# An expert layer's rows added onto a sum in DRAM, and a float32 output projection made of three passes over high and low parts

## The edit

The router's tile step writes a pair per chosen slot, the token's id and its weight, into a table that begins with pad ids past the tokens. `sum_dram` is zeroed while the projection runs. The pairs of block 0 are loaded alone, those of all others in one load of three DMAs; per block GpSimd copies a block's pairs into small tiles. The outputs are scaled by their weight as they leave PSUM, and GpSimd adds them onto `sum_dram` at the token's row by two indirect DMAs. Behind the last block the sum is read, multiplied by `g2` and added to `x1`. In the projection `w_out` and `y` are split into high and low parts (float32r), and each float32 matmul becomes three passes. The splits of `w_out` stand in the last mixer tile on ScalarE and VectorE. The load of the experts' biases, of the second half of block 0's weights, and ScalarE's first casts of weights stand later.

```diff
-        h2_dram = nc.dram_tensor("h2_dram", [T, D], F32, kind="Internal").ap()
-        slot_dram = nc.dram_tensor("slot_dram", [TABLE, 1], I32, kind="Internal").ap()
-        rows_dram = nc.dram_tensor("rows_dram", [SLOTS, D], F32, kind="Internal").ap()
+        h2_dram = nc.dram_tensor("h2_dram", [T + CAP, D], F32, kind="Internal").ap()
+        slot_dram = nc.dram_tensor("slot_dram", [TABLE, 2], I32, kind="Internal").ap()
+        sum_dram = nc.dram_tensor("sum_dram", [T + CAP, D], F32, kind="Internal").ap()
...
-            sp.dma_start(w_o[:], a["w_out"][0].rearrange("(k p) n -> p k n", p=P)).then_inc(rt_loaded, 16)
+            sp.dma_start(w_o[:], a["w_out"][0].rearrange("(k p) n -> p k n", p=P)).then_inc(wo_loaded, 16)
...
+            n_blocks = sp.value_load(blocks[0:1, 0:1], min_val=NE, max_val=NE + MAXOV)
+            last = sp.value_load(blocks[0:1, 2:3], min_val=NE - 1, max_val=NE + MAXOV - 1)
+            pair = lambda d, i: d[2 * i * P:2 * (i + 1) * P, :].rearrange("(a p) d -> p a d", p=P)
+            sp.wait_ge(chunk_done, last * NCH + NHI)
+            apart(sp)
+            for i in range(NT // 2):
+                sp.dma_start(res[i][:], pair(x1_dram, i)).then_inc(res_loaded, 16)
+            sp.wait_ge(chunk_done, n_blocks * NCH)
+            apart(sp)
+            sp.wait_ge(rows_added, n_blocks * 32)
+            apart(sp)
+            for i in range(NT // 2):
+                sp.dma_start(sums[i][:], pair(sum_dram, i)).then_inc(sums_loaded[i], 16)
+            for t in range(NT):
+                sp.wait_ge(added, 2 * t + 2)
+                sp.dma_start(out[0][t * P:(t + 1) * P, :], res[t // 2][:, t % 2, :]).then_inc(out_stored, 16)
+            sp.wait_ge(out_stored, 16 * (NT + NT))
...
+            def low_y(t, s):
+
+                pool.wait_ge(y_hi, split_base + t + 1)
+                nc.gpsimd.tensor_tensor(y_low[s][:], y_in[s][:], y_high[s][:].bitcast(F32), ALU.subtract).then_inc(y_lo, 1)
...
+            pool.wait_ge(y_stored, 16 * NT)
             nc.gpsimd.memset(zero_i[:], 0).then_inc(table_zero, 1)
-            pool.wait_ge(table_zero, 1)
-            table = slot_dram.rearrange("(p n) a -> p (n a)", p=P)
-            pool.dma_start(table[0:CH, :], zero_i[0:CH, :]).then_inc(table_cleared, 16)
-            pool.dma_start(table[CH:, :], zero_i[CH:, :]).then_inc(table_written, 16)
-            pool.wait_ge(table_cleared, 16)
-            pool.wait_ge(table_written, 16)
+            nc.gpsimd.memset(blank[:], 0.0).then_inc(table_zero, 1)
+            pool.wait_ge(table_zero, 2)
+            nc.gpsimd.tensor_copy(zero_i[:, :, 0], cst("pad")).then_inc(table_zero, 1)
+            pool.wait_ge(table_zero, 3)
+            pool.dma_start(slot_dram.rearrange("(p n) a -> p (n a)", p=P),
+                           zero_i[:].rearrange("p n a -> p (n a)")).then_inc(table_cleared, 16)
+            pool.dma_start(sum_dram.rearrange("(p n) d -> p n d", p=CH),
+                           blank[:].unsqueeze(1).broadcast_to([CH, (T + CAP) // CH, D])).then_inc(table_cleared, 16)
+            pool.dma_start(h2_dram[T:, :].rearrange("(p n) d -> p n d", p=CH),
+                           blank[:].unsqueeze(1).broadcast_to([CH, CAP // CH, D])).then_inc(table_cleared, 16)
...
                 for k in range(TOPK):
                     nc.gpsimd.indirect_dma_start(slot_dram, bass.IndirectOffsetOnAxis(now_i[:, t, k:k + 1], 0),
-                                                 token_i[:, t:t + 1], None).then_inc(table_written, 16)
+                                                 entry[:, t, k, :], None).then_inc(table_written, 16)
...
+                if t == 2:
+                    pool.wait_ge(table_cleared, 16 * 3)
                 place(t - 2)
+                if t + 2 < NT:
+                    low_y(t + 2, t % 2)
             for t in range(NT - 2, NT):
...
-            def load_ids(b):
-
-                wait(pool, x_gathered, b * 32)
-                pool.dma_start(slot_ids[:, 0:1], slot_dram[bass.ds(b * CAP, P), :]).then_inc(ids_loaded, 16)
-                pool.dma_start(slot_ids[0:CAP2, 1:2], slot_dram[bass.ds(b * CAP + P, CAP2), :]).then_inc(ids_loaded, 16)
+            def load_ids(blocks_of, n):
+
+                src = slot_dram[blocks_of * CAP:(blocks_of + n) * CAP, :].rearrange("(b c) a -> c b a", c=CAP)
+                dst = ids_all[:, blocks_of:blocks_of + n]
+                pool.dma_start(dst[:, :, 0, :], src[0:P]).then_inc(ids_loaded, 16)
+                for half in range(2):
+                    pool.dma_start(dst[half * CAP2:(half + 1) * CAP2, :, 1, :], src[P:CAP]).then_inc(ids_loaded, 16)
...
+            def ids_to_next(b):
+
+                wait(pool, x_gathered, b * 32)
+                apart(pool)
+                nc.gpsimd.tensor_copy(ids_next[:], ids_all[:, bass.ds(b, 1)].rearrange("p a h w -> p (a h) w")
+                                      ).then_inc(ids_moved, 1)
+
+            load_ids(0, 1)
+            pool.wait_ge(ids_loaded, 48)
+            ids_to_next(0)
             gather(0)
             pool.wait_ge(slots_ready, 2)
...
-            with pool.Fori(0, n_blocks) as b:
-                load_ids(b + 1)
-                gather(b + 1)
-                for ci in POOL_CHUNKS:
-                    low_part(b, ci)
-
-
-            further = pool.value_load(blocks[0:1, 1:2], min_val=0, max_val=MAXOV)
-            pool.wait_ge(rows_stored, n_blocks * 32)
-            pool.wait_ge(xt_hi, n_blocks * 3 + 3)
-            pool.wait_ge(xt_lo, n_blocks * 3 + 3)
+            load_ids(1, NE + MAXOV)
+            pool.wait_ge(ids_loaded, 96)
...
+            def ids_to_out(b):
+
+                if not (isinstance(b, int) and b == 0):
+                    pool.wait_ge(rows_added, b * 32)
+                apart(pool)
+                nc.gpsimd.tensor_copy(ids_out[:], ids_all[:, bass.ds(b, 1)].rearrange("p a h w -> p (a h) w")
+                                      ).then_inc(ids_moved, 1)
+
+            def add_rows(b):
+
+                pool.wait_ge(ids_moved, b * 2 + 3)
+                pool.wait_ge(y_main, b * 2 + 2)
+                pool.wait_ge(y_rest, b * 2 + 2)
+                apart(pool)
+                nc.gpsimd.indirect_dma_start(sum_dram, bass.IndirectOffsetOnAxis(ids_out[:, 0, 0:1], 0), y_out[:], None,
+                                             compute_op=ALU.add).then_inc(rows_added, 16)
+                nc.gpsimd.indirect_dma_start(sum_dram, bass.IndirectOffsetOnAxis(ids_out[0:CAP2, 1, 0:1], 0),
+                                             fold_down[0:CAP2].rearrange("p a n -> p (a n)"), None,
+                                             compute_op=ALU.add).then_inc(rows_added, 16)
+
+            def next_rows(b):
+                ids_to_next(b)
+                gather(b)
+
+            def block_of(b):
+                next_rows(b + 1)
+                low_part(b, POOL_CHUNKS[0])
+                add_rows(b - 1)
+                low_part(b, POOL_CHUNKS[1])
+                low_part(b, POOL_CHUNKS[2])
+                low_part(b, POOL_CHUNKS[3])
+                ids_to_out(b)
+
+            next_rows(1)
+            for ci in POOL_CHUNKS:
+                low_part(0, ci)
+            ids_to_out(0)
+            block_of(1)
+            with pool.Fori(2, n_blocks) as b:
+                block_of(b)
+            last = pool.value_load(blocks[0:1, 2:3], min_val=NE - 1, max_val=NE + MAXOV - 1)
+            add_rows(last)
+            pool.wait_ge(rows_added, n_blocks * 32)
...
-            def fetch(table, source, first):
-                for j in range(NT * TOPK):
-                    n = first + j
-                    if n >= NROWS:
-                        pool.wait_ge(row_used, n - NROWS + 1)
-                    nc.gpsimd.indirect_dma_start(rows[n % NROWS][:], None, source,
-                                                 bass.IndirectOffsetOnAxis(table[:, j:j + 1], 0)
-                                                 ).then_inc(row_loaded[n % NROWS], 16)
...
+            def high_out(piece):
+
+                if piece == 0:
+                    act.wait_ge(wo_loaded, wo_base + 16)
+                half, ks = piece // 2, slice(piece % 2 * KH, piece % 2 * KH + KH)
+                cols = slice(half * 512, (half + 1) * 512)
+                nc.scalar.copy(wo_high[:, ks, cols], w_o[:, ks, cols]).then_inc(wo_hi, 1)
+
+            def high_y(t, s):
+
+                act.wait_ge(yx_loaded[s], (t - s) * 16 + 32)
+                nc.scalar.copy(y_high[s][:], y_in[s][:]).then_inc(y_hi, 1)
...
+                if not more_tiles:
+                    high_out(0)
+                    high_out(1)
                 if more_tiles:
                     square_k(n)
                 take_pv(m)
                 factors(m, 0)
+                if not more_tiles:
+                    high_y(0, 0)
                 if more_tiles:
                     take_q(n)
                 factors(m, 1)
+                if not more_tiles:
+                    high_out(2)
+                    high_out(3)
```

(217 more changed lines are left out.)

56 lines of the change are left out of this document (17 added, 39 removed).

## What the kernel has to compute

```python
def reference(x, ...):
    ...
    y = jnp.concatenate([y_swa, y_gla], axis=-1) @ w_out      # 1024x1024 @ 1024x1024
    x = x + g1 * y
    h = rms_norm(x, norm2_g) * (1.0 + sc2) + sh2
    x = x + g2 * routed_experts(h, ...)
...
def routed_experts(h, ...):
    top_vals, top_idx = lax.top_k(xt @ w_router + b_router, 4)
    top_w = jax.nn.softmax(top_vals, axis=-1)
    ...                                   # each expert's tokens are brought together
    g = jnp.minimum(xb @ w_gate[e] + b_gate[e], 7.0)
    u = jnp.clip(xb @ w_up[e] + b_up[e], -7.0, 7.0)
    yb = (g * jax.nn.sigmoid(1.702 * g) * (u + 1.0)) @ w_down[e] + b_down[e]
    y = jnp.zeros((T, D), jnp.float32).at[slot_tok].add(yb * slot_w[:, None])
```

## The kernel as it stood

| What | Before |
|---|---|
| median of 3 runs | 2457.49 us |
| the profiled execution, its own time | 2456.73 us |
| its span in the trace | 2455.0 us |
| PE / DVE / ACT / POOL busy | 89% / 64% / 49% / 39% |
| chain that ended last: PE, DVE, DMA | 75%, 14%, 4% |
| DMA moved | 547.31 MB, mean 223 GB/s |
| GpSimd's (software) DMA queue | 15200 packets, 42.84 MB |

### Profiler output for the unedited kernel

How to read it: one execution, slowest core, us unless ns; L and a number is a source line. 1 busy time by engine, 2 the same in 40 slices (tenths; PEclk the granted TensorE clock), 3 DMA queues, 4 the chain that set the end, 5 groups by cost and what they waited for, 6 DMA issues and landing times.

```text
span 2455.0 us, 31386 instructions
## 1 busy us (share of the span) xinstructions
PE 2189.5 (89%) x9872; PEld 1639.3 (67%) x9873; DVE 1577.9 (64%) x1868; ACT 1204.3 (49%) x1490; POOL 956.9 (39%) x419
## 2 busy tenths in 40 slices
PE   6599999997995999999999999999999999999950
PEld 2356666664554777788788877887778787877840
DVE  1056666655456575687688756875667686756867
ACT  0022222222013475587688745874457675755830
POOL 0311111100123352375467533753335463533754
PEclk9799999997996999999999999999999999999985
DMA  9201111113365596799799966996668796967948
GB/s 341 83 9 52 51 51 51 43 43 132 135 212 177 189 319 196 247 369 331 260 362 382 344 214 231 368 341 214 214 211 318 260 355 219 318 206 245 370 147 307
DMA packets 254056, 547.31 MB, mean 223 GB/s; under 512 B 17100, under 2 KB 17532, under 8 KB 252872
## 3 DMA queue, kind: packets, MB, share of 16 engines
q1 hardware_dynamic: 231656, 478.91, 56.0%
q0 software_dynamic: 15200, 42.84, 5.4%
q10 hardware_dynamic: 7168, 25.17, 2.6%
HBM read 504.85 MB, written 42.02 MB: 223 GB/s over the span
## 4 chain that ended last, share of the span: by engine, by line
PE 75%; DVE 14%; DMA 4%; issue 3%; ACT 2%; POOL 2%; SPq 1%; DVEq 0%; POOLq 0%; ACTq 0%
PE pj L2106 14%; PE pj L2107 13%; PE pj L2108 13%; PE pj L1741 6%; DVE w_lo L1544 5%; PE pj L1903 3%; PE pj L2099 2%; PE gb L2112 2%; PE gb L2111 2%; PE sa L2112 2%; PE sa L2111 2%; DMA rows<-rows_dram,slot_main 2%; PE pj L1721 1%; PE pj L1748 1%; DVE ada_late L1318 1%
## 5 line engine op out<-in xcount | busy, mean ns | idle before, releaser
L700 POOL TENSOR_TENSOR w_lo<-raw,w_hi 128x2048 fp32r<-128x2048 f32 x128 | 643.0, 5037 | 598.1 <-ACT w_hi L944 598.1
L944 ACT CAST w_hi<-raw 128x2048 fp32r<-128x2048 f32 x384 | 720.9, 1912 | 1.6
L1544 DVE TENSOR_TENSOR w_lo<-raw,w_hi 128x2048 fp32r<-128x2048 f32 x256 | 632.6, 2523 | 2.5 <-ACT w_hi L944 0.6
L2106 PE MATMUL pj<-w_hi,xT 128*128 128x512 f32 x1024 | 407.7, 398 | 0.0
L2107 PE MATMUL pj<-w_hi,xT 128*128 128x512 f32 x1024 | 403.3, 394 | 0.0
L2108 PE MATMUL pj<-w_lo,xT 128*128 128x512 f32 x1024 | 402.6, 393 | 0.0
L2106 PEld LDWEIGHTS pj<-w_hi,xT 128*128 128x128 f32 x1024 | 195.2, 191 | 47.3 <-issue 6.4
L2108 PEld LDWEIGHTS pj<-w_lo,xT 128*128 128x128 f32 x1024 | 194.8, 190 | 41.5
L2107 PEld LDWEIGHTS pj<-w_hi,xT 128*128 128x128 f32 x1024 | 195.2, 191 | 40.3
L2106 PE MATMUL pj<-w_hi,actT 128*128 128x512 f32 x512 | 203.0, 396 | 14.4 <-DVE actT L1613 10.0
L1741 PE MATMUL pj<-w_in_sb,hT 128*128 128x512 f32 (+1 forms) x512 | 210.4, 564 | 0.9 <-DVE hT L1147 0.9
(11 more groups left out here) (340 smaller groups left out, 3541.5 us busy)
## 6 DMA issues: line engine op xcount, KB each, us to landing
raw<-in_w_gate SPq DMA_DIRECT2D x128, 1024.0 KB, 7.2
raw<-in_w_up SPq DMA_DIRECT2D x128, 1024.0 KB, 7.3
raw<-in_w_down SPq DMA_DIRECT2D x128, 1024.0 KB, 5.2
rows_dram<-y_out ACTq DMA_DIRECT2D x32, 512.0 KB, 6.9
ada_late<-in_w_ada SPq DMA_DIRECT2D x7, 2048.0 KB
ada<-in_w_ada SPq DMA_DIRECT2D x5, 2048.0 KB
w_in_sb<-in_w_in SPq DMA_DIRECT2D x1, 9280.0 KB, 29.4
rows_dram<-rest_io ACTq DMA_DIRECT2D x32, 256.0 KB, 7.3
```

What stands on the lines that cost most here:

```text
L700: nc.gpsimd.tensor_tensor(w_lo[ci][:], raw[ci][:], w_hi[ci % NHI][:].bitcast(F32), ALU.subtract).then_inc(lo_pool, 1)
L944: nc.scalar.copy(w_hi[ci % NHI][:], raw[ci][:]).then_inc(hi_ready, 1)
L1544: nc.vector.tensor_tensor(w_lo[ci][:], raw[ci][:], w_hi[ci % NHI][:].bitcast(F32), ALU.subtract).then_inc(lo_dve, 1)
L2106: nc.tensor.matmul(main[:], moved[:, k, 0, :], hi, start=False, stop=False)
```

## Expected

Between projection and tail, TensorE was taken as the bound (1249.75 of 1290 us busy). The terms summed as 2457.5 - 43 - 8 + 10 + 8 + 5 = about 2430 us, range 2404 to 2450 us.

## On the chip

Run time stayed within half a per cent, up by 0.33%.

The change made the kernel slower: 2464.81 us against 2457.47 us, medians of 16 runs each, ratio 1.0033 (95% interval 1.0025 to 1.0041). The forecast was 2430 us.

A forecast was written before the change was run, and what follows sets the result against it.

The forecast's parts named there:

- The tail: Behind the last expert product: scatter with an add, first load, 16 VectorE operations and last store take 42 us; gain 43 us.
- The projection: Token tiles' halves: 5.5 us as 24 passes instead of 7.13 us; at most 25 us saved, 8 us counted.
- The last mixer tile: Before the projection: four casts and four subtracts of 2.30 us and a wait for all of w_out; 10 us lost.
- The experts' start: First expert's casts start after the slot table, and its ids come in one long load; 8 us lost.
- The experts: Expert blocks: id-load packets go, a read of the old sum comes; near DMA's limit this may cost 5 us.
- the strongest way to the other side: Slow DRAM adds delay the next block's output copy: 3 us on 31 blocks, 93 us, about 2520 us; slower overall: 0.09.

## Afterwards

### Why the prediction was wrong

The direction was wrong: a gain was forecast, and the kernel became slower, by 7.3 us in the medians. The main cause of the measured outcome: **the split projection put a cast of `y` on ScalarE ahead of the exponential of the previous tile's top logits. The cast waits for a load, the load for a store, and the next tile's store now waits for the exponential; so the period of a token tile rose from 16.8 to 21.8 us. Putting the exponential, and ahead of the loop a square and a copy, in front of the casts on ScalarE, with no work taken out, gave 26 us back (2464.81 to 2438.59 us).** Up to 8 of these 26 us are a wait of VectorE's cast of the chosen experts' numbers beside GpSimd's subtract, which the same order had brought about. The second cause is the zero fill of the sum, which ran beside the stores and loads of that stage. Moved into the mixer alone, it gave 21 us back (2443.52 us), and both together 47 us (2417.48 us).

1. *The tail: 43 us gained.* Right in kind, too small in size. It gained 51.9 us (89.2 to 37.3 us behind the last product). The scatter with its issue took 8.5 us (2430.67 to 2439.18 us) for 10 counted, the first load 4.83 us for 7, the last store about 3 us for 5, and the 16 VectorE operations 19.3 us for 20. The old tail was counted to its last addition, 85 us, and ran to the end of the span, 89 us.

2. *The projection: 8 us gained, at most 25.* This is the step that failed. The step saw that a load of 5.48 us with a cast and a subtract behind it stands in each buffer's return, but took a shorter TensorE time as at least some gain, and did not follow the order of ScalarE's instructions. With the projection put back alone the kernel took 2432.99 us, so here the split cost 32 us. With the projection put back and the fill moved (2409.34 us), TensorE's halves of 6.9 us set the pace, 16.9 us a tile. With the split, ScalarE's order turned and the fill moved (2417.48 us), the round of the two buffers set it, also 16.9 us a tile: in that round the cast and the subtract added 3.7 us, and TensorE's part was only 1.2 us shorter. With two buffers and these operations between them the 25 us were not to be had. The 25 us were also worked out from passes of 0.23 us, and TensorE, now waiting once a round, ran part of them at 0.43 us, where its granted clock was 0.50 (1.2 GHz). The Trainium skill, in its page Perfetto Trace Analysis, section Tensor Engine Instruction (MATMUL, LD_WEIGHTS), says that the queues of VectorE, ScalarE and GpSimd are strictly first in, first out. The trace agrees: the 0.20 us exponential stood behind a cast that waited 12.56 us.

3. *The last mixer tile: 10 us lost to the splits of w_out.* Wrong in its cause. The first store of `h2` came at 626.4 us for 618.1 us, but without the split it came at 623.5 us, and at 625.4 us with the fill moved too. The three other kernels with the split have it at 622.3 to 628.0 us. So the delay, 4 to 10 us over these six kernels, belongs to the scatter half, and a cost of the splits of `w_out` does not show beside that spread. The tile's norm waits for GpSimd, which first waits for the last store of `y` and clears the tables. Before its norm VectorE stood idle 8.3 us for GpSimd in the changed kernel.

4. *The zero fill had no term.* The change's text had it, the sum had not. 4864 KB went out over 28.8 us, and the store and the load beside it took 13.24 and 14.07 us, for 2.87 and 4.26 us with the fill elsewhere.

5. *The experts' start: 8 us lost.* From the last store of `h2` to the first product were 41.7 us before and 46.1 us after, so 4.4 us, and not by the way that was counted. The ids' one long load (13.7 and 14.8 us to landing) held GpSimd until 839.9 us, but its first subtract waited for ScalarE anyway. All of the 4.4 us lie ahead of ScalarE's cast of the biases, which now waited for the biases' load, put later by the change; from that cast to the product it is 13.7 us in both kernels.

```profile
819.62 5.00 DMA b_raw<-in_b_down
...
824.72 1.48 ACT bias_hl L1141
```

6. *The experts: 5 us lost.* They took 2.6 us more, 1590.8 for 1588.2 us, and the six kernels with the scatter lie between 1583.3 and 1590.8 us, so no loss is shown. A scatter with an add landed 8.4 to 9.5 us from issue at the median (the stores before: 6.9 and 7.3 us), and its successor waited for none: the strongest way to the other side, a scatter too slow for its block, did not come about. The slower side was reached by another way that the prediction had not named.

### What to carry to other kernels

When an instruction that waits for a transfer is put into an engine's queue, look at what stands behind it there: if that work leads, by other engines, to the transfer after the next, double buffering is lost and the stage runs at its latency. Before making matmuls shorter in a stage, work out the round of its buffers (store, load, every operation between); here the round was as long as TensorE's work, and nothing was gained. A bulk clear can slow what runs beside it: here 4864 KB beside the token tiles' stores and loads cost 21 us. In the mixer, where the DMA share from 100 to 150 us had been 0.04, TensorE was busy for 44.2 of those 50 us with the clear and without. So place it where DMA is nearly idle.

### What the runs showed of the hardware beside that

A cast of 128x4 elements on VectorE took 2.15 us when GpSimd's subtract of 128x1024 elements (2.33 us) had started 0.2 us ahead of it, and took 0.17 us in the kernel before, where GpSimd had no such work. It stood in the ring of four tiles. The Trainium skill, SBUF — State Buffer, section Who interferes with whom, says that a VectorE cast can enter a mode that takes the port pair shared with GpSimd, and that whoever comes second waits for the whole instruction of the other; the trace agrees with this, as the cast ended (722.71 us) just as the subtract did (722.68 us). With the exponential ahead of the cast on ScalarE, VectorE's cast came before the subtract and took 0.17 us in all eight tiles. So of the ring's 21.8 us up to 2 us were this wait; it was not tried by itself.

The scatter with an add kept GpSimd for 2.68 us a 128-row issue on average over the experts' steady stretch (3.47 us at the median of all 32), and 1.63 us for 64 rows, where a gather took 1.67 us for 128 rows and 1.51 us for 64. It cost nothing that shows here, as GpSimd was busy 705 of 1290 us in the experts' steady stretch.
